# Unread products behind the last combine, root rows without a diagonal, and two unsplit rows of w_2

## The diff under test

It has three parts. The last two rows of w_2's second block are no longer split: TensorE multiplies them in fp32 from the slab, with a stationary tile `whole` that holds the unsplit hidden values and zeros beside them; GpSimd fills it. The root of the norm goes to TensorE as a broadcast stationary column against an identity that holds the square root of D, for all three norms. And behind the last `combine` TensorE runs eight products into a bank that nobody reads, four behind the second and four behind the third of the four products of the last w_mod block.

```diff
+WHOLE = 2
 def pieces(b):
-    return [(k, KP) for k in range(0, row_tiles("split", b), KP)]
+    return [(k, KP) for k in range(0, row_tiles("split", b) - WHOLE * (b == B_END - 1), KP)]
...
+            nc.gpsimd.memset(ident_root[:, :], 0.0).then_inc(s_ident, 1)
+            pool.wait_ge(s_ident, 3)
+            for i, (dst, first, fill) in enumerate(((ident, 0, 1.0), (stack, 0, 1.0), (stack, OWN, 1.0),
+                                                    (ident_root, 0, float(D) ** 0.5))):
...
             root(1, OWN)
+            nc.gpsimd.memset(whole[:, :, OWN:TOK], 0.0).then_inc(s_wfill, 1)
+            pool.wait_ge(s_g, B_DOWN - B_UP)
+            nc.gpsimd.tensor_copy(whole[:, :, 0:OWN], hidden[:, (B_DOWN - 1 - B_UP) % 2, :, :]).then_inc(s_wrow, 1)
             root(2, OWN)
...
             def copy_halves(b):
                 act.wait_ge(s_used, before[b + 1])
+                if b == B_END - 1:
+                    act.wait_ge(s_whole, 1)
...
-            def root_diagonal(i, n):
-                dve.wait_ge(s_root, i + 1)
-                nc.vector.tensor_scalar(diag[0:n, 0:n], ident[0:n, 0:n], rstd[0:n, 0:1], float(D) ** 0.5,
-                                        ALU.mult, ALU.mult)\
-                    .then_inc(s_diag, 1)
...
             def root_to_rows(i, n):
 
-                pe.wait_ge(s_diag, i + 1)
-                nc.tensor.matmul(root_rows[:, 0:n], ones[0:n, :], diag[0:n, 0:n], start=True, stop=True)\
-                    .then_inc(s_rows, 1)
+                pe.wait_ge(s_root, i + 1)
+                nc.tensor.matmul(root_rows[:, 0:n], rstd[0:n, 0:1].broadcast_to([n, P]), ident_root[0:n, 0:n],
+                                 start=True, stop=True).then_inc(s_rows, 1)
...
+            def whole_rows():
+
+                b = B_END - 1
+                pe.wait_ge(s_wfill, 1)
+                pe.wait_ge(s_wrow, 1)
+                pe.wait_ge(*landed("split", b, KF - WHOLE))
+                for k in range(KF - WHOLE, KF):
+                    ins = nc.tensor.matmul(total[b % 2][:, :], whole[:, k % 2, :], weight("split", b, k),
+                                           start=False, stop=k == KF - 1)
+                ins.then_inc(s_whole, 1)
...
-            todo["split", B_END - 1, len(pieces(B_END - 1)) - 1] = [(combine, B_END - 1)]
+            todo["split", B_END - 1, len(pieces(B_END - 1)) - 1] = [(whole_rows,), (combine, B_END - 1)]
...
+            for i in range(2):
+                pe.wait_ge(s_mod, MOD_TILES * LAST_MOD + 2 + i)
+                for k in range(4):
+                    nc.tensor.matmul(ps[6][:, :], h2_hl[:, k, :], w_hi[:, k, 0:NB], start=True, stop=True)
             token_products(2, OWN, x2, KW, KD)
             root_to_rows(2, OWN)
```

More of the change, by code:

```diff
@@ L118, in build @@
         ident = sb("ident", [P, P])
+        ident_root = sb("ident_root", [P, TOK])
         stack = sb("stack", [P, OWN])
@@ L154, in build @@
         x2 = sb("x2", [P, KD, OWN])
+        whole = sb("whole", [P, WHOLE, TOK])
         res = merged
@@ L179, in build @@
         s_root = sem("rstd_ready")
-        s_diag = sem("rstd_diagonal_ready")
         s_rows = sem("rstd_rows_ready")
@@ L197, in build @@
         s_used = sem("piece_used")
+        s_whole = sem("whole_rows_used")
+        s_wfill, s_wrow = sem("whole_rows_cleared"), sem("whole_rows_filled")
         s_copy = sem("block_halves_copied")
@@ L303, in _ @@
             nc.gpsimd.memset(stack[:, :], 0.0).then_inc(s_ident, 1)
-            pool.wait_ge(s_ident, 2)
-            for i, (dst, first) in enumerate(((ident, 0), (stack, 0), (stack, OWN))):
+            nc.gpsimd.memset(ident_root[:, :], 0.0).then_inc(s_ident, 1)
+            pool.wait_ge(s_ident, 3)
+            for i, (dst, first, fill) in enumerate(((ident, 0, 1.0), (stack, 0, 1.0), (stack, OWN, 1.0),
+                                                    (ident_root, 0, float(D) ** 0.5))):
                 if first:
-                    pool.wait_ge(s_ident, 2 + i)
-                nc.gpsimd.affine_select(out=dst[:, :], in_=dst[:, :], compare_op=ALU.not_equal, fill=1.0, base=-first,
+                    pool.wait_ge(s_ident, 3 + i)
+                nc.gpsimd.affine_select(out=dst[:, :], in_=dst[:, :], compare_op=ALU.not_equal, fill=fill, base=-first,
                                         pattern=[[-1, dst.shape[1]]], channel_multiplier=1).then_inc(s_ident, 1)
@@ L611, in ffn_input @@
                 split_lo(B_UP, 0)
-                root_diagonal(1, OWN)
                 split_lo(B_UP, 1)
@@ L630, in _ @@
             mod_tiles(0)
-            dve.wait_ge(s_ident, 5)
+            dve.wait_ge(s_ident, 7)
             square_sums(0, TOK)
             mod_tiles(1)
-            root_diagonal(0, TOK)
             dve.wait_ge(s_early, 16)
@@ L689, in _ @@
             out_weighted(0, KW)
-            root_diagonal(2, OWN)
             for q in range(2):
@@ L763, in product @@
                                                start=i == 0 and k == 0 and w is w_hi,
-                                               stop=i == len(pieces(b)) - 1 and k == rows - 1 and w is w_lo)
+                                               stop=i == len(pieces(b)) - 1 and k == rows - 1 and w is w_lo
+                                               and b < B_END - 1)
                 ins.then_inc(s_used, 1)
+            def whole_rows():
[7 more added lines that the diff above has]
+                ins.then_inc(s_whole, 1)
             def combine(b):
@@ L824, in _ @@
             token_products(0, TOK, x_t)
+            pe.wait_ge(s_ident, 7)
             root_to_rows(0, TOK)
             pe.wait_ge(s_early, 16)
-            pe.wait_ge(s_ident, 5)
             todo = {("split", b, 1): [(combine, b - 1)] for b in range(1, B_END) if b not in (B_WO, B_UP)}
```

## The computation

```python
mod = (silu(c) @ w_mod + b_mod).reshape(1, 6, D)         # D = 1024
h = rmsnorm(x, g_mix) * (1 + scale1) + shift1
z = h @ w_in                                              # six branch inputs, three gates
merged = g0 * (gmlp(...) @ w_pa) + g1 * (pool(...) @ w_pb) + g2 * (conv(...) @ w_pc)
x = x + gate1 * (merged @ w_o)
h = rmsnorm(x, g_ffn) * (1 + scale2) + shift2
a, b = split(h @ w_13)                                    # D_FF = 2816
x = x + gate2 * ((silu(a) * b) @ w_2)
return rmsnorm(x, g_final)                                # x * rsqrt(mean(x * x) + 1e-6) * g
```

## The kernel as it stood

| what | value |
|---|---|
| median of 2 runs | 308.2 us (307.53 to 308.87) |
| time of the profiled execution | 308.47 us |
| its span on the slowest core (7) | 306.8 us |
| spans of the eight cores | 302.7 to 306.8 us |
| TensorE busy | 217.2 us (71%) |
| VectorE busy | 228.1 us (74%) |
| ScalarE busy | 151.0 us (49%) |
| DMA queue 1, share of the 16 engines | 94.7% |

### One profiled run, no edit

The page is one execution under the profiler, slowest core; times in us unless marked ns, Lnnn a source line. Parts: engine busy times, 40 slices in busy tenths (PEclk is TensorE's granted clock), DMA queues, the critical chain, the costliest instruction groups (busy, mean ns, idle before and its releaser), DMA issues.

```text
span 306.8 us, 2665 instructions; the slowest of 8 cores (302.7 to 306.8 us)
## 1 busy us (share of the span) xinstructions
PE 217.2 (71%) x862; PEld 145.4 (47%) x862; DVE 228.1 (74%) x320; ACT 151.0 (49%) x195; POOL 15.2 (5%) x25
## 2 busy tenths in 40 slices
PE   4131195695986956589877349289999889879862
PEld 1130033254353435467656337268776556546431
DVE  0658637447088497889777699898998978899884
ACT  3000235060140517269784543638988687777720
POOL 1010001000003001020003000100000000000000
PEclk9999999598697995769999859859999999999995
DMA  7999999999999999999999999999999999999921
GB/s 175 294 340 342 335 338 335 331 324 331 342 340 328 342 334 326 349 326 347 327 334 354 326 348 322 338 329 332 346 338 332 334 345 335 337 327 327 320 84 34
DMA packets 14848, 97.00 MB, mean 316 GB/s; under 512 B 1649, under 2 KB 1905, under 8 KB 4210
## 3 DMA queue, kind: packets, MB, share of 16 engines
q1 hardware_dynamic: 14832, 96.82, 94.7%
q10 hardware_dynamic: 2, 0.01, 0.0%
HBM read 96.56 MB, written 0.26 MB: 316 GB/s over the span
## 4 chain that ended last, share of the span: by engine, by line
DMA 39%; issue 36%; PE 13%; DVE 7%; SPq 2%; ACT 1%; POOL 0%; POOLq 0%; DVEq 0%; ACTq 0%
DMA raw<-in_w_in 29%; DMA raw<-in_w_p 10%; PE bank L725 6%; PE bank L761 5%; DVE w_lo L496 3%; PE bank L774 2%; SPq L291 2%; DVE raw L453 1%; ACT w_hi L368 1%; DVE part L571 1%; POOL rstd L326 0%; ACT L393 0%; DVE merged L577 0%; DVE merged L575 0%; DVE h L559 0%
## 5 line engine op out<-in xcount | busy, mean ns | idle before, releaser
L496 DVE TENSOR_TENSOR w_lo<-raw,w_hi 128x1024 fp32r<-128x1024 f32 x118 | 142.6, 1232 | 47.2 <-ACT w_hi L368 46.3
L368 ACT ACTIVATE w_hi<-raw 128x1024 fp32r<-128x1024 f32 x118 | 122.2, 1054 | 86.9 <-DMA raw<-in_w_in 60.7
L761 PE MATMUL bank<-w_hi,h_hl 128*128 128x512 f32 x168 | 77.5, 461 | 26.5 <-DVE w_lo L496 22.4
L761 PE MATMUL bank<-w_lo,h_hl 128*128 128x512 f32 x168 | 71.5, 425 | 0.0
L453 DVE SCALAR_TENSOR_TENSOR raw<-raw,c_act 128x1024 f32<-128x1024 f32 x48 | 57.4, 1240 | 11.6 <-DMA raw<-in_w_mod 11.4
L761 PEld LDWEIGHTS bank<-w_hi,h_hl 128*128 128x128 f32 x168 | 34.9, 208 | 48.2 <-issue 27.2
L725 PE MATMUL bank<-raw,h 128*128 128x512 f32 x64 | 36.3, 731 | 23.4 <-DMA raw<-in_w_in 23.4
L761 PEld LDWEIGHTS bank<-w_lo,h_hl 128*128 128x128 f32 x168 | 35.1, 209 | 5.8 <-issue 0.2
L725 PEld LDWEIGHTS bank<-raw,h 128*128 128x128 f32 x64 | 14.9, 241 | 42.7 <-issue 36.5
L774 PEld LDWEIGHTS bank<-stack,halves 128*128 128x128 f32 x232 | 31.0, 199 | 6.7 <-ACT halves L382 4.8
L774 PE MATMUL bank<-stack,halves 128*128 128x64 f32 x232 | 30.9, 279 | 1.9 <-ACT halves L382 1.8
(11 more groups left out here) (102 smaller groups left out, 117.3 us busy)
## 6 DMA issues: line engine op xcount, KB each, us to landing
raw<-in_w SPq DMA_DIRECT2D x27, 1024.0 KB, 28.1
raw<-in_w_in SPq DMA_DIRECT2D x24, 1024.0 KB, 31.3
raw<-in_w_mod SPq DMA_DIRECT2D x22, 1024.0 KB, 29.6
raw<-in_w_p SPq DMA_DIRECT2D x6, 1024.0 KB, 31.4
raw<-in_w SPq DMA_DIRECT2D x12, 512.0 KB, 20.4
raw<-in_w_o SPq DMA_DIRECT2D x4, 1024.0 KB, 30.9
raw<-in_w_mod SPq DMA_DIRECT2D x4, 512.0 KB, 14.9
early<-in_early SPq DMA_DIRECT2D x1, 721.0 KB, 12.8
```

The costliest lines, as they stand in the source:

```text
L368: nc.scalar.activation(w_hi[:, (p - 1) % SPLIT_RING, 0:rows * NB], weight("split", b, k, rows), ACT.Copy)\
L496: nc.vector.tensor_tensor(w_lo[:, at_i, 0:rows * NB], weight("split", b, k, rows), w_hi[:, at_i, 0:rows * NB].bitcast(fp32), ALU.subtract) ...
L761: ins = nc.tensor.matmul(total[b % 2][:, :], stationary(b, k0 + k), w[:, at_i, k * NB:(k + 1) * NB], start=i == 0 and k == 0 and w is w_hi ...
```

## Forecast, written ahead of the run

The prediction took the end as its own chain behind a weight stream loading the DMA engines nearly throughout. Its terms, -1.0 + 0.5 - 0.4 - 0.25 - 0.3, made about -1.5 us: 306.8 us, range 305.5 to 308.4.

## Timing with the edit

The kernel needs nearly the same time, 0.35% less.

The changed kernel takes 307.15 us (median of 43 runs, 305.65 to 310.4), the one before 308.12 us (median of 42 runs made beside them). The ratio is 0.9965, 95% interval 0.9953 to 0.9978: 1.1 us less, between 0.7 and 1.4. The ratio leaves out runs in a slower state of the chip, such as the one of 310.4 us. The profiled execution took 306.02 us with a span of 304.3 us, against 308.47 and 306.8.

A forecast was written before the change was run, and what follows sets the result against it.

The forecast's parts named there:

- The last low half goes, and 1.0 us is won: Before the last w_mod product: VectorE's last low half (1.23 us) goes, but transfers until 297.5 us limit the gain to 1.0 us.
- The unread products delay the token products by 0.5 us: Behind the last combine: eight unread products end near 299.8 us, the residual's first tile is there at 299.3, costing 0.5 us.
- The full clock gives 0.4 and 0.25 us: At the end on TensorE: token products take 0.7 instead of 1.11 us, root rows 0.43 instead of 0.69.
- The diagonal gives 0.3 us: At the last norm: dropping the root's diagonal saves its 0.25 us and a handoff, 0.3 us in all.
- The earlier norms count nothing: Ahead of the FFN: the same step without the diagonal counts nothing, as the stream sets the pace there.
- The way to a slower end: Clock falls before the unread products or stays low: they take 3.4 us, hold token products past 301 us; time 309.0 us.

## Afterwards

### Why the prediction was right in direction and size, and wrong in two of its terms

The main cause of the gain (308.12 to 307.15 us, ratio 0.9965, which is 1.1 us): the chain behind the last w_mod product became 0.73 us shorter, 8.22 to 7.49 us in the median of the cores. 0.43 us of that is TensorE's clock, held by the eight unread products. Without them the stretch was 7.92 us. 0.26 us is the diagonal's step between GpSimd and TensorE: with it back the stretch was 7.75 us. The prediction of 306.8 us, 1.4 under the 308.2 it started from, lies at the upper edge of what was measured (0.7 to 1.4), and two of its terms were wrong in opposite directions: 1.0 us put on the low half was far too much, and 0.5 us put against the unread products was not there. That the total came so close is partly luck.

- **"The last low half goes, and 1.0 us is won": wrong.** I took the gap between the end of the transfers at 297.5 us and the start of the last w_mod product at 298.55 as free. The product starts about 0.48 us behind its last transfer by windows of 0.1 us (0.37 to 0.59 on all cores where it was not late), so of 1.15 us on the slowest profiled core only 0.67 could be won, and on six of eight cores nothing. VectorE now waits for the slabs: 0.94 us ahead of the first. With the rows split again the stretch behind the last product stayed at 7.50 us and the kernel still kept 0.26% over the one before, of the change's 0.35%. The unsplit rows alone gave 0.6 us (0.2 to 1.1) in the time of the slowest core, but 0.33 us (0.17 to 0.49) in the mean span of the eight. With three of the last four w_mod products halved, which leaves half of those sums out and takes 1.6 us of work off VectorE, the ratio was 0.9964, no better than the change's own.
- **"The unread products delay the token products by 0.5 us": wrong.** They started 0.15 us late on the slowest profiled core and then ran in 0.75 us, as all their tiles were nearly there, so the sum of squares came 2.82 us behind the last w_mod product on every core (2.96 to 3.04 before). On the other seven cores the token products were not late at all. On that core the two fp32 rows ran right behind the split products (1.88 us, estimated 1.9), and the combine ended 1.70 us ahead of where the token products could start, not 1.4. The eight take 2.1 us. With sixteen the stretch was 9.05 us, which shows where such a delay begins.
- **"The full clock gives 0.4 and 0.25 us": right in kind, too high.** Token products fell from 1.11 to 0.90 us on seven cores. They can't end sooner, since they follow the residual tile by tile, so the stretch around them gave 0.21 us and not 0.4. The root's product fell from 0.69 to 0.43 us, on one core only to 0.68, where the clock had dropped again. By the run without the unread products the clock's part is 0.43 us in all, 0.65 in the prediction; it may be somewhat less, as the clock also lasts on some cores without them (to the token products on one of eight in that kernel, on five of eight with the unsplit rows alone). The granted clock was 0.50 before and 1.00 after in the window from 300 to 301 us. The Trainium skill, "TensorE: Matmul & The Clock Gate", Part 1, section "What's actually happening", says that half rate is the default and activity releases it. For the fall back to that default the traces agree: without the unread products half rate returned within a pause of 2.87 us in which TensorE did nothing.
- **"The diagonal gives 0.3 us": right.** From the power to the root's product it went from 1.07 to 0.72 us, and 0.07 of these 0.35 were given back behind the product.
- **"The earlier norms count nothing": nothing in the runs speaks against it,** but something does change there: the norm ahead of the FFN became 0.57 us longer, as the last part tells.
- **The way to a slower end** (unread products at half clock, 3.4 us) is real and rare: on one core of the run with the rows split again they took 3.33 us and delayed the sum of squares by 0.48 us. On the other 31 cores of the four kernels with eight of them they took 2.10 to 2.30.

The stretch behind the last product explains 0.73 of 1.1 us. The rest fits the room that the slowest profiled core had in front of its last product (0.67 us). Two of eight cores had it before, and one of eight with the rows split again, where it wasn't the slowest; by the mean span of the cores it is worth 0.17 us, which fits all six kernels of the experiments. How often the slowest core has it is open, and an interval of 0.7 to 1.4 us does not ask for it. Each of the three kernels with one part undone kept 0.25 to 0.26% with intervals that overlap the full change's; the times do not separate the parts, the stretches in the traces do.

### What to carry to other kernels

At the end of a weight stream ask first when the last slab lands, and add the time from landing to the first instruction that uses it (here 0.36 us from the end of the last data packet, 0.48 as read off windows of 0.1 us): work taken off the engine in front of that point only becomes a wait, while everything behind it counts in full. Unread products that bridge a pause of TensorE pay if they end before the next real product can start (eight did, sixteen cost about 1.4 us), so measure the pause on every core and tie them to an event that doesn't leave a gap ahead of them.

### What the runs showed of the hardware that was not expected

**Slabs land one by one at the pace of a single DMA engine.** In the kernel with halved products each of the last slabs arrived about 1.25 us behind the one before, while hardly anything was moving any more. Windows of the changed kernel, core 0, with the last product at 295.28:

```profile
293.50:294.00 0.50, 0.39 (x4) 0.39 (x4) 0.50 (x2) 0.06 (x1) 0.00 (x0) 1.00 0.06 25
294.00:294.50 0.50, 0.50 (x7) 0.50 (x7) 0.49 (x3) 0.00 (x0) 0.00 (x0) 1.00 0.06 25
```

A share of 0.06 is one of 16 engines, at 25 GB/s. A sixteenth of a slab of 512 KB is 32 KB, 1.3 us at that rate, by an estimate from these numbers. The packets of that core agree: from 292.9 us to the last, which ends at 294.90, packets of 4 KB run one at a time, every 0.16 us, and eight of them (32 KB) take 1.25 us. So it reads as if the most delayed engine carries its part of one slab after the other, and each slab is complete only with it. It isn't always one: on core 1 of the kernel with halved products two packets at a time ran to within 0.2 us of the end. The Trainium skill, "DMA: Bandwidth & Descriptors", section "Why a DMA increments its semaphore by 16 and not by 1", says that up to 16 engines finish independently and only the full count means that all data landed; the windows and the waits agree. Which engine it is, and why it lags, was not looked at.

**A power on GpSimd is held up by VectorE's subtractions.** At the norm ahead of the FFN the diagonal had kept two low halves apart. Timeline, core 7, after:

```profile
194.50 2.35 DVE L501 TENSOR_TENSOR w_lo<-raw,w_hi 128x1024 fp32r<-128x1024 f32 x2
194.65 2.60 POOL L332 TENSOR_TENSOR rstd<-sq_sum,half 64x1 f32<-64x1 f32 x1 [27.88 <-DVE diag L487]
...
197.31 0.69 PE L714 MATMUL bank<-ident_root,rstd 64*128 64x64 f32 x2 [3.33 <-POOL rstd L332]
198.03 0.75 DVE L620 TENSOR_TENSOR h<-h,bank 128x256 f32<-128x256 f32 x2 [1.18 <-PE bank L714]
```

Before, on core 7, the root's product took 0.43 us there. The power stood beside one low half:

```profile
194.16 1.21 DVE L496 TENSOR_TENSOR w_lo<-raw,w_hi 128x1024 fp32r<-128x1024 f32 x1
194.31 1.47 POOL L326 TENSOR_TENSOR rstd<-sq_sum,half 64x1 f32<-64x1 f32 x1 [26.83 <-DVE diag L476]
```

Before, and with the diagonal back, it took 1.47 us and ended 0.41 us behind the first low half. Now the two low halves follow each other without a gap, and it takes 2.60 us on every core and ends 0.40 us behind the second. At the last norm, on the path to the end, the same power takes 0.67 us and ends 0.42 us behind a VectorE instruction of 0.41 us that also reads two tiles of SBUF; what it would take without that neighbour was not tried. Taking the diagonal away made this norm longer, from 3.11 to 3.68 us between the sum of squares and the first row product. In the stretch from 193 to 201 us the DMA share was 1.00 before and 1.01 after, so the stream seems to have hidden it; the same windows show 343 and 333 GB/s, and no run separates the two. The Trainium skill, "GPSIMD Engine Reference", section "1. Specifications", has the SBUF interfaces shared with VectorE and names instructions with two SBUF inputs as a cause of contention. The low half is such an instruction, and the trace agrees.
